# Attention products in halves, and pooled sums by head, in a hybrid decoder step

**Profile.** How to read it: one execution, slowest core, us unless ns; L and a number is a source line. 1 busy time by engine, 2 the same in 40 slices (tenths; PEclk the granted TensorE clock), 3 DMA queues, 4 the chain that set the end, 5 groups by cost and what they waited for, 6 DMA issues and landing times. The chain is left out here.

```text
span 1019.1 us, 16163 instructions
## 1 busy us (share of the span) xinstructions
PE 967.0 (95%) x5358; PEld 837.5 (82%) x5359; DVE 743.3 (73%) x1627; ACT 440.6 (43%) x736; POOL 231.2 (23%) x236
## 2 busy tenths in 40 slices
PE   6999999999999999999999999969999999999980
PEld 6998898988889888898886888858888888888860
DVE  5965467855658455685558765589999999999985
ACT  6621122121220111301213122138888988988964
POOL 0001220012200122001221110032434434443332
PEclk9999999999999999999999999979999999999995
DMA  9511105111051110511218342289999999999956
GB/s 316 180 42 54 41 22 175 41 53 38 26 173 32 50 45 21 177 39 36 80 35 283 149 153 97 105 307 410 395 388 394 400 393 387 397 394 384 360 204 244
DMA packets 76323, 191.59 MB, mean 188 GB/s; under 512 B 13712, under 2 KB 48828, under 8 KB 63827
## 3 DMA queue, kind: packets, MB, share of 16 engines
q1 hardware_dynamic: 61355, 159.10, 41.4%
q0 software_dynamic: 14752, 31.03, 10.0%
q10 hardware_dynamic: 144, 0.52, 0.1%
HBM read 172.70 MB, written 38.68 MB: 207 GB/s over the span
## 5 line engine op out<-in xcount | busy, mean ns | idle before, releaser
L1409 DVE TENSOR_TENSOR w_lo<-w,w_hi 128x1024 fp32r<-128x1024 f32 x128 | 150.5, 1218 | 0.3
L832 ACT ACTIVATE w_hi<-w 128x1024 fp32r<-128x1024 f32 x128 | 129.5, 1069 | 3.3 <-PE bank L946 3.3
L944 PE MATMUL bank<-w_hi,xT_hi 128*128 128x512 f32 x256 | 102.9, 402 | 2.4 <-issue 2.2
L2158 PE MATMUL bank<-wvg_hi,hT_hi 128*128 128x512 f32 x256 | 104.3, 408 | 0.0
L2513 POOL TENSOR_TENSOR mixed<-onorm,pgate 128x256 f32<-128x256 f32 x36 | 39.0, 1082 | 275.8 <-DVE onorm L2329 275.8
L2158 PE MATMUL bank<-wvg_lo,hT_hi 128*128 128x512 f32 x256 | 100.9, 394 | 0.0
L2158 PE MATMUL bank<-wvg_hi,hT_lo 128*128 128x512 f32 x256 | 100.7, 393 | 0.0
L946 PE MATMUL bank<-w_hi,xT_lo 128*128 128x512 f32 x256 | 100.2, 391 | 0.0
L945 PE MATMUL bank<-w_lo,xT_hi 128*128 128x512 f32 x256 | 99.7, 390 | 0.0
L1965 ACT ACTIVATE v<-bank 128x256 f32<-128x256 f32 x32 | 12.3, 383 | 201.2 <-PE bank L2159 201.2
L944 PE MATMUL bank<-hT_hi,wuqk_hi 128*128 128x344 f32 x288 | 94.8, 329 | 0.1
(11 more groups left out here) (300 smaller groups left out, 2408.2 us busy)
## 6 DMA issues: line engine op xcount, KB each, us to landing
w<-in_w_dram SPq DMA_DIRECT2D x96, 1024.0 KB
raw<-in_w_in_dram SPq DMA_DIRECT2D x57, 256.0 KB, 3.4
mixed_d<-mixed POOLq DMA_DIRECT2D x32, 128.0 KB, 2.2
sample_state<-in_state_ret_dram SPq DMA_DIRECT2D x16, 256.0 KB, 3.8
out_dram<-sample_state SPq DMA_DIRECT2D x16, 256.0 KB, 3.5
mixed_in<-mixed_d SPq DMA_DIRECT2D x8, 512.0 KB, 4.3
x_again<-in_x_prompt_dram SPq DMA_DIRECT2D x8, 512.0 KB, 3.5
h_d<-h POOLq DMA_DIRECT2D x8, 512.0 KB, 3.0
```

The costliest lines, as they stand in the source:

```text
L832: act.activation(hi, whole_w, ACT.Copy).then_inc(S["up_hi"], 1)
L944: pe.matmul(out, lhs[0], rhs[0], start=first, stop=False)
L1409: dve.tensor_tensor(lo, whole_w, hi, ALU.subtract).then_inc(S["up_lo"], 1)
L2158: g = pe.matmul(gates, x[xi], wvg[wi][:, 1:3, k, :], start=first, stop=last)
```

**Timings so far.**

- time, median of 3 runs: 1015.94 us (1015.56 to 1016.12)
- the profiled execution: its own time, its span: 1020.83 us, 1019.1 us
- TensorE (PE) busy: 967.0 us, 95% of the span
- TensorE's weight loads (PEld) busy: 837.5 us, 82%
- VectorE (DVE) busy: 743.3 us, 73%
- ScalarE (ACT) busy: 440.6 us, 43%
- GpSimd (POOL) busy: 231.2 us, 23%
- DMA: 191.59 MB, mean 188 GB/s
- TensorE from 340 to 370 us: busy, granted clock: 30.00 of 30.00 us, 1.00
- VectorE from 340 to 370 us: busy: 15.70 of 30.00 us
- TensorE from 280 to 310 us: busy, granted clock: 28.29 of 30.00 us, 0.94
- TensorE from 580 us to the end: busy, granted clock: 400.34 of 439.00 us, 0.96

**Computes.**

```python
h = rmsnorm(x, g_mix)
u, q, k, v, ga, gb = split(h @ w_in)
# pooling: group g has window w = 2, 4, 8, 16; 128 channels in, 256 out
s = cs[:, hi:hi + L, sl] - cs[:, hi - w:hi - w + L, sl]          # sum over the window
pooled = s / n - u
out = einsum('blgc,gcd->blgd', pooled, w_pool) * pool_scale
# retention: 4 heads, chunks of 128 tokens
def step(s, qkv):
    qc, kc, vc = qkv
    scores = einsum('bihk,bjhk->bhij', qc, kc) * dmask
    o = einsum('bhij,bjhv->bihv', scores, vc) + einsum('bihk,bhkv->bihv', qc, s) * xi
    s = g_chunk * s + einsum('bjhk,bjhv->bhkv', kc * zeta, vc)
    return s, o
mixed = sigmoid(ga) * out + sigmoid(gb) * head_group_norm(ret, ret_gn)
x = x + mixed @ w_out
x = x + hier_moe(rmsnorm(x, g_ffn))
```

**Change tried.** The operands of three of the attention's products are written as two halves of type fp32r, and the product is the sum of three: scores times values, keys times values, and (in heads 0 to 2) the pooled rows times their weights. VectorE writes the low halves of scores, keys, values, pooled rows and pooled weights; the high halves of keys and values are what ScalarE wrote before, now of type fp32r. The samples' pooled row in heads 0 to 2 becomes two products. The pooled sums take as many doublings as the head's window needs, in place of three with a factor of 0 or 1. On VectorE the pooled weights come after the pooled sums, and the end of the samples' group norm moves from the rotation loop to the end of chunk 0. On SyncE the loads for the pooled rows move from before to after the second half of the sample states, and the group norm's gain is loaded by head.

```diff
-        vb = [rb.place(f"v{i}", [P, DV], F32) for i in range(2)]
+        vb = [rb.place(f"v{i}", [P, DV], F32R) for i in range(2)]
-        kz = [rb.place(f"kz{i}", [P, P], F32) for i in range(2)]
-        scm = [rb.place(f"scm{i}", [P, P], F32) for i in range(2)]
+        kz = [rb.place(f"kz{i}", [P, P], F32R) for i in range(2)]
+        scm = [rb.place(f"scm{i}", [P, P], F32R) for i in range(2)]
...
+        line_hi, line_lo = (nc.alloc_sbuf_tensor_at(f"line_{n}", [P, SPAN + 1], F32R, offset=rb.where[at])
+                            for n, at in (("hi", "line0"), ("lo", "line1")))
+        wp_hi, wp_lo = (nc.alloc_sbuf_tensor_at(f"wp_{n}", [P, DV], F32R, offset=rb.where[at])
+                        for n, at in (("hi", "wp"), ("lo", "ps_b")))
...
@@ sync: pool_loads, head
+                    sp.wait_ge(S["so_mm"], after(4 * h - 3))
+                    sp.wait_ge(S["sgn_done"], after(9 * h))
...
-                sp.dma_start(ps_b[:, :], pool_scale[0:1, bass.ds(h * DV, DV)].to_broadcast([P, DV]))\
-                    .then_inc(misc_in, 16)
+                for row, dst in ((pool_scale, ps_b), (ret_gn, gn_b)):
+                    sp.dma_start(dst[:, :], row[0:1, bass.ds(h * DV, DV)].to_broadcast([P, DV])).then_inc(misc_in, 16)
...
-                        if i == 2:
+                        if i == 3:
                             pool_loads(h, False)
...
@@ tensor: attend_samples, before, attend
+                        pooled = sample_bank(h)[Q3:P, DV:2 * DV]
+                        if h == H - 1:
+                            pe.matmul(pooled, ps32[:, :], wp[:, :], start=True, stop=True)
+                        else:
+                            pe.matmul(pooled, ps32[:, :], wp_hi[:, :].bitcast(F32), start=True, stop=False)
+                            pe.matmul(pooled, ps32[:, :], wp_lo[:, :].bitcast(F32), start=False, stop=True)
...
                     pe.wait_ge(S["kz_ev"], after(9 * h + c))
+                    pe.wait_ge(S["scm_done"], after(8 * h + c))
...
-                    pe.matmul(banks[6][:, DV:2 * DV], line[1][:, HIST + c * P:HIST + (c + 1) * P], wp[:, :],
-                              start=True, stop=True)
-                    pe.wait_ge(S["scm_done"], after(8 * h + c + 1))
+                    at = slice(HIST + c * P, HIST + (c + 1) * P)
+                    if h == H - 1:
+                        pe.matmul(banks[6][:, DV:2 * DV], line[1][:, at], wp[:, :], start=True, stop=True)
+                    else:
+                        three(pe, banks[6][:, DV:2 * DV], [line_hi[:, at], line_lo[:, at]],
+                              [wp_hi[:, :], wp_lo[:, :]], True, True)
+                    pe.wait_ge(S["scm_done"], after(8 * h + c + 1 + (c == 0 and h == H - 1)))
                     pe.wait_ge(S["v_ev"], after(9 * h + c + 1))
-                    o = pe.matmul(banks[6][:, 0:DV], scm[s][:, :], vb[s][:, :], start=True, stop=(c == 0))
+                    values = [vb[s][:, :], v_lo[:, :]]
+                    o = three(pe, banks[6][:, 0:DV], [scm[s][:, :], scm_lo[s][:, :]], values, True, c == 0)
...
-                    pe.matmul(banks[7][:, 0:DV], kz[s][:, :], vb[s][:, :], start=True, stop=True)\
+                    three(pe, banks[7][:, 0:DV], [kz[s][:, :], kz_lo[s][:, :]], values, True, True)\
                         .then_inc(S["kv_mm"], 1)
...
@@ vector: head
-                    elif n == 7:
-                        finish_rest(h - 1, CH)
...
+                def low_k(c):
+                    dve.wait_ge(S["kz_ev"], after(9 * h + c + 1))
+                    dve.scalar_tensor_tensor(out=kz_lo[c % 2][:, :], in0=banks[4][:, 0:P], scalar=head_col(0),
+                                             in1=kz[c % 2][:, :], op0=ALU.mult, op1=ALU.subtract)
+                def low_v(c):
+                    dve.wait_ge(S["v_ev"], after(9 * h + c + 1))
+                    dve.tensor_tensor(v_lo[:, :], banks[2 + c % 2][:, 0:DV], vb[c % 2][:, :], ALU.subtract)
...
-                    dve.tensor_tensor(scm[c % 2][:, :], banks[5][:, 0:P], head_tab(h, 0, P), ALU.mult)\
+                    steps.do(dve.tensor_tensor(scores_f[s][:, :], banks[5][:, 0:P], head_tab(h, 0, P), ALU.mult))
+                    steps.do(dve.tensor_copy(scm[s][:, :], scores_f[s][:, :]))
+                    dve.tensor_tensor(scm_lo[s][:, :], scores_f[s][:, :], scm[s][:, :], ALU.subtract)\
                         .then_inc(S["scm_done"], 1)
...
+                    for gap in [2 << level for level in range(h)]:
+                        lo = 2 * gap - 1
+                        steps.do(dve.tensor_tensor(dst[:, lo:SPAN], src[:, lo - gap:SPAN - gap], src[:, lo:SPAN], ALU.add))
+                        src, dst = dst, src
...
+                def pooled_weights():
+                    dve.wait_ge(misc_in, 64 * h + 64)
+                    if last:
+                        dve.tensor_tensor(wp[:, :], wp_raw[:, :], ps_b[:, :], ALU.mult).then_inc(S["wp_ready"], 1)
+                    else:
+                        steps.do(dve.tensor_tensor(ps_b[:, :], wp_raw[:, :], ps_b[:, :], ALU.mult))
+                        steps.do(dve.tensor_copy(wp_hi[:, :], ps_b[:, :]))
+                        dve.tensor_tensor(wp_lo[:, :], ps_b[:, :], wp_hi[:, :], ALU.subtract).then_inc(S["wp_ready"], 1)
+                def pool_halves():
+                    at = slice(HIST, HIST + SEQ)
+                    dve.wait_ge(S["ut_mm"], after(h + 1))
+                    steps.do(dve.tensor_copy(line_hi[:, at], line[1][:, at]))
+                    dve.tensor_tensor(line_lo[:, at], line[1][:, at], line_hi[:, at], ALU.subtract)\
+                        .then_inc(S["pool_ready"], 1)
...
                 for c in range(NT):
                     if c == 0:
-                        pool_means()
+                        if last:
+                            pooled_weights()
+                        pool_sums()
+                        if not last:
+                            pooled_weights()
...
                     if c < CH:
+                        low_k(c)
                         scores(c)
...
                         grow_state(c - 1)
+                        if c < CH:
+                            low_v(c)
...
+                    if c == 0:
+                        low_v(0)
+                        if not last:
+                            pool_halves()
+                        if not first:
+                            finish_rest(h - 1, CH)
```

More of the change, by code:

```diff
@@ L223, in step_kernel @@
         hc = rb.place("hc", [P, H, HCW], F32)
-        gn_b = rb.place("gn_b", [P, D], F32)
+        gn_b = rb.place("gn_b", [P, DV], F32)
+        v_lo = rb.place("v_lo", [P, DV], F32R)
+        kz_lo = [rb.place(f"kz_lo{i}", [P, P], F32R) for i in range(2)]
+        scm_lo = [rb.place(f"scm_lo{i}", [P, P], F32R) for i in range(2)]
+        scores_f = [nc.alloc_sbuf_tensor_at(f"scores{i}", [P, P], F32, offset=rb.where[f"scm_lo{i}"]) for i in range(2)]
         line = [rb.place(f"line{i}", [P, SPAN + 1], F32) for i in range(3)]
@@ L636, in step_kernel @@
         NORM_GROUPS = ((0, 2), (2, 4), (4, 6), (6, 9))
-        GAINS = 16 * (2 + NB)
+        GAINS = 16 * (1 + NB)
         def tile_of(n):
@@ L1738, in _ @@
                 sp.dma_start(wvg_raw[:, j, :, :], w_in[:, :, col:col + DV]).then_inc(wvg_in[j], 16)
-            sp.dma_start(gn_b[:, :], ret_gn[0:1, :].to_broadcast([P, D])).then_inc(gains_in, 16)
             sp.dma_start(pool_s[0, :, 0:HIST - 1, :], state_pool[0, :, 1:HIST, :]).then_inc(fixed_out, 16)
@@ L1785, in pool_loads @@
                     carried(sp, "sp")
+                    sp.wait_ge(S["so_mm"], after(4 * h - 3))
+                    carried(sp, "sp")
+                    sp.wait_ge(S["sgn_done"], after(9 * h))
+                    carried(sp, "sp")
                 sp.dma_start(hist[0:NB * HIST, :], state_pool[0].rearrange("b r c -> (b r) c")
@@ L1920, in head @@
                         act.wait_ge(S["pool_ready"], after(h))
+                        act.wait_ge(S["o_mm"], after(8 * h))
                         act.wait_ge(S["ut_mm"], after(h))
@@ L2046, in attend_samples @@
                             pe.wait_ge(S["o_used"], after(9 * h + 8))
-                        pe.matmul(sample_bank(h)[Q3:P, DV:2 * DV], ps32[:, :], wp[:, :], start=True, stop=True)
+                        pooled = sample_bank(h)[Q3:P, DV:2 * DV]
[4 more added lines that the diff above has]
+                            pe.matmul(pooled, ps32[:, :], wp_lo[:, :].bitcast(F32), start=False, stop=True)
                     read(n - 3)
@@ L2077, in first_products @@
                     if i == 6:
-                        pe.wait_ge(misc_in, 48)
+                        pe.wait_ge(misc_in, 64)
                         pe.transpose(banks[4][:, 0:NB * HIST], hist[0:NB * HIST, :],
@@ L2101, in head @@
                     if n == 7:
-                        pe.wait_ge(misc_in, 48 * h + 48)
+                        pe.wait_ge(misc_in, 64 * h + 64)
                         pe.wait_ge(S["kz_ev"], after(9 * h))
```

(40 more changed lines are left out.)

**Outcome.** The kernel now needs 0.54% less time.

The changed kernel takes 0.9946 of the time before (95% interval 0.9932 to 0.9959; medians of 11 executions each, 1010.75 and 1016.82 us). On the time of 1015.94 us that is 1010.5 us, 5.5 us less. An execution differs from the next by some microseconds (1008.92 to 1015.01 us for the changed kernel), and the two profiled ones are not typical: before it took 1020.83 us, more than any of the 11 timed beside it, after it took 1008.92 us, the least of its 11. The spans, 1019.1 and 1007.3 us, therefore show more than the change is worth.

What follows compares the result with a forecast made beforehand. The prediction took TensorE to bound the kernel in the heads' chunks and summed 1015.94 - 6.2 + 1.3 - 0.5 = 1010.5 us, between 1006.5 and 1014.2, with 0.81 for faster by over 0.2%.

Steps and rivals of the forecast that it cites:

- 88 products x 0.07 us = 6.2 us: In the heads' chunks, each of 64 attention and 24 pooled float32 products replaced by three of halves saves TensorE 0.07 us.
- The samples' pooled row in two products, +1.3 us: In 3 heads the samples' pooled row becomes two float32 products on TensorE, costing about 3 x 0.43 = 1.3 us.
- VectorE's added 1.2 us per chunk fits in its idle time: A copy and three subtractions per chunk, about 1.2 us, fit VectorE's 4.65 us idle before the state's update; TensorE doesn't wait.
- The orders give back 0.5 us: At the head's start, later pooled loads and a group norm moved out of the rotation loop gain 0.5 us.
- The way to slower: the first attention product waits for the pooled halves: Pooled halves behind first chunk's values on VectorE: 2 to 3 us waits, three heads, about 7.5 us, 1018.5 us; slower: 0.07.
- What follows the heads moves with them: Work after the heads starts after them, so the gain, net about 5 us, should reach the end.

**Why the prediction was right, and what in it was not.**

The forecast was 1010.5 us, and the time is 0.9946 x 1015.94 = 1010.5 us. Such an exact hit is luck, as shown below: two terms of more than 8 us each that were left out cancel. The main cause is the one the forecast named: in the chunks TensorE sets the pace, and three products of halves cost it less than one of full float32. The chunk's period fell from 10.47 to 10.23 us, which is 7.1 us over 32 chunks; with these products alone put back as full float32 the period was 10.46 us again and the whole gain was lost (ratio 1.0028). But the gain reaches the time only together with the moved and shortened work at the head's start: without that the ratio was 1.0029.

- *88 products x 0.07 us = 6.2 us.* Right in kind, a little small: 7.1 us by the periods, 0.08 us for each. The Trainium skill, in "FP8 and Floating Point Precision", section TensorE Precision Notes, says that true float32 takes four passes through the array. The trace comes near to it: 0.43 us for 256 columns against 0.12 us for a product of halves, 3.6 times.
- *The samples' pooled row in two products, +1.3 us.* Right: in each of three heads TensorE takes 0.43 us longer from the pooled row's start to the samples' next keys-times-values product (in the first, 156.65 to 158.06 us in place of 159.27 to 160.25).
- *VectorE's added 1.2 us per chunk fits in its idle time.* Right in the chunks, though the work is 1.63 us, since the rounding copy of the scores takes 0.68 us. Without the low halves on VectorE the period was 10.22 us, the same. At the head's start there is no idle time for it: with VectorE's old orders, its longer pooled sums among them, the rounding made chunk 0's scores 1.6, 1.6 and 0.8 us later in heads 1 to 3, TensorE waited that long for them, and the kernel lost 4.0 +- 1.7 us.
- *The orders give back 0.5 us.* This is the step that failed, hidden by a sum that came out. It took the moved loads and the moved norm for a small bonus and put the shorter pooled sums at nothing. Together they are a condition of the gain: with all of them put back and the products left in halves the ratio was 1.0029, 8.4 +- 2.1 us above the changed kernel. On the other side the forecast left out what the rest of the change costs at the head's start: by the same run, 2.9 us slower than before in spite of 7.1 us gained in the chunks and 1.3 us paid for the samples' row, hence 2.9 + 7.1 - 1.3 = 8.7 us, a remainder and not a measurement of its own. The two omissions, 8.7 us of cost and 8.4 us of gain, nearly cancel, so that counting only 0.5 us of gain did no harm. What the orders and shorter sums do in the kernel before, without the halves, was not tried.
- *Where these microseconds lie.* With SyncE's order alone put back the kernel lost 6.6 +- 1.7 us: the sample states and weight pieces left SyncE behind four small loads, TensorE waited 4.5 us for the sample states, and 3.41 us at half the clock followed the longest wait. With VectorE's orders and sums alone it lost 4.0 us, as said. The two sum to 10.6 us, which agrees with 8.4 within the uncertainty. Of the 8.7 us of cost the traces show 4.4, the waits for the low scores with what follows them. The rest is not shown. The changed kernel with all orders put back waited 3.8 us for sample states; its queue holds one load more (0.43 us), and VectorE's update of the head's last state comes 0.75 us later than before the change. But the one trace of the kernel before has 2.6 us of such waits and 3.41 us at half the clock too, in an execution 4.0 us above the median of 11, and whether its faster executions have them stays open.
- *The way to slower: the first attention product waits for the pooled halves.* It did not come. These halves were done at about 196.7 us in head 1, and TensorE showed no wait there. With VectorE's old orders a wait did come, but of 3.9 us in three heads in place of 7.5, before chunk 1's keys are transposed, and for chunk 0's low scores.
- *What follows the heads moves with them.* From TensorE's first transposition for the output projection to the end it is 485.7 us before and 484.3 us after (1019.1 - 533.4 and 1007.3 - 523.0), so the gain reaches the end.

**What to carry to other kernels.**

When one engine bounds the inside of a loop and a chain of others bounds its seams, price the two apart: a saving inside counts in full only if the seam's chain keeps up, and here the same products made the kernel 5.5 us faster with the seam's work reordered and shortened, and 2.9 us slower without. Moved or dropped instructions in a diff deserve a sum of their own, with the change's other parts in place, because they may pay for a cost that the change itself brings. A total that comes out is not evidence for its terms; run the parts.

**What the runs showed of the hardware.**

A copy of 128x128 from float32 to fp32r took 0.50 to 0.68 us on VectorE in chunks 2 to 7 of each head and 0.23 us in chunks 0 and 1. What differs is GpSimd: its addition lies over all 24 of the slow copies and over none of the 8 fast ones. Its timeline in the changed kernel, and in the one without the low halves on VectorE:

```profile
239.15 0.73 POOL L2564 TENSOR_TENSOR mixed<-onorm,pgate 128x256 f32<-128x256 f32 x1 [5.22 <-DVE onorm L2347]
```

```profile
240.14 1.24 POOL L2558 TENSOR_TENSOR mixed<-onorm,pgate 128x256 f32<-128x256 f32 x1 [4.89 <-DVE onorm L2347]
```

The slow copy, 239.29 to 239.97 us, starts 0.14 us into GpSimd's addition and ends just after it. In the other kernel VectorE runs a product and a subtraction with both inputs in SBUF about that time (from 239.91 and 240.10 us), and it is GpSimd's addition that is long, 1.24 us, with VectorE's at 0.28 and 0.68. The Trainium skill, in "GPSIMD Engine Reference", section Key points, says that GpSimd shares its SBUF interfaces with VectorE and contends with it where VectorE runs in a two-port mode or has two SBUF inputs. The rows agree that they contend. In both it is the one that started later that takes longer than elsewhere: the copy, 0.14 us after the addition, and the addition, 0.04 us after the subtraction. No run here took the overlap away by itself.

The other surprise is how much a short wait can cost TensorE: in the kernel with SyncE's old order, after 2.16 us without work, the granted clock was 0.50 for 3.41 us, and products of 344 columns started 0.29 us apart in place of 0.16. It need not: behind waits of 0.68 and 1.64 us in the same kernel the clock stayed 1.00, and in the kernel with two of the products cut to one each, 3.41 us at 0.50 followed a wait of 1.96 us and none followed one of 2.00 us.
